# A decoder kernel with streamed experts: where the last gate's conditioning rows are loaded and summed, and when the first expert weights are requested

**Trace summary.** One profiled execution on the slowest core, in us unless ns is written; L12 is line 12 of the kernel. 1 busy time (PEld: TensorE's weight loads), 2 busy tenths in 40 slices (PEclk: granted clock), 3 DMA queues, 4 the chain that ended last, 5 costly groups with the idle time before them and its releaser, 6 DMA issues.

```text
span 1236.3 us, 25859 instructions
## 1 busy us (share of the span) xinstructions
PE 1146.2 (93%) x11020; PEld 625.6 (51%) x11020; DVE 548.2 (44%) x886; ACT 281.9 (23%) x482; POOL 67.1 (5%) x118
## 2 busy tenths in 40 slices
PE   1899879999998899799999999999999999999985
PEld 1789867778878898523333333333333333233322
DVE  6799888687757999740121121011201211210225
ACT  0556334334426664310010010000100100100100
POOL 2100000000112001010000000000000000000101
PEclk9999989999999999899999999999999999999998
DMA  9974777999965846999999999999999999999991
GB/s 337 311 259 137 277 251 290 340 359 392 359 204 161 283 151 213 403 408 385 411 399 411 411 398 413 412 396 412 410 391 412 404 399 408 395 402 411 412 397 65
DMA packets 156952, 423.08 MB, mean 342 GB/s; under 512 B 21052, under 2 KB 75104, under 8 KB 145568
## 3 DMA queue, kind: packets, MB, share of 16 engines
q1 hardware_dynamic: 146720, 395.16, 83.8%
q0 software_dynamic: 6080, 20.31, 4.5%
q10 hardware_dynamic: 4032, 5.90, 1.4%
HBM read 405.60 MB, written 15.73 MB: 341 GB/s over the span
## 4 chain that ended last, share of the span: by engine, by line
PE 54%; SPq 11%; DVE 6%; DMA 5%; issue 2%; ACT 1%; POOL 0%; DVEq 0%; ACTq 0%
PE bank L1363 27%; PE bank L1377 15%; SPq L487 4%; SPq L488 4%; PE bank L341 4%; PE bank L343 3%; PE bank L342 3%; DMA raw_w<-in_moe_w_down_dram 3%; SPq L497 2%; DVE u_low L1538 1%; DMA u_raw<-in_w_in_dram 1%; DMA raw_u<-in_ffn_w_up_dram 1%; DVE mod_acc L1527 1%; DVE score L1582 0%; PE bank L964 0%
## 5 line engine op out<-in xcount | busy, mean ns | idle before, releaser
L1363 PE MATMUL bank<-raw_w,xg 128*32 128x512 f32 (+1 forms) x4608 | 461.3, 559 | 7.3 <-DMA raw_w<-in_moe_w_up_dram 4.6
L1363 PEld LDWEIGHTS bank<-raw_w,xg 128*32 128x32 f32 x4608 | 154.3, 110 | 311.4 <-issue 303.3
L1914 DVE TENSOR_TENSOR he<-he,bank 128x256 f32<-128x256 f32 (+1 forms) x72 | 25.7, 384 | 527.4 <-ACT he L895 527.2
L1377 PE MATMUL bank<-raw_w,heT 128*32 128x512 f32 x2112 | 231.2, 592 | 2.7 <-DMA raw_w<-in_moe_w_down_dram 2.7
L895 ACT ACTIVATE he<-bank 128x256 f32<-128x256 f32 (+1 forms) x72 | 21.2, 367 | 577.9 <-PE bank L1363 577.9
L1377 PEld LDWEIGHTS bank<-raw_w,heT 128*32 128x32 f32 x2112 | 71.3, 110 | 156.2 <-issue 153.6
L1527 DVE SCALAR_TENSOR_TENSOR mod_acc<-mod_row,c_act,mod_acc 128x1024 f32<-128x1024 f32 x70 | 89.9, 1284 | 6.8 <-DVE mod_acc L1527 0.9
L341 PE MATMUL bank<-u_high,hT_H 128*128 128x256 f32 x256 | 75.2, 294 | 3.4 <-DVE u_low L1538 2.6
L343 PE MATMUL bank<-u_high,hT_L 128*128 128x256 f32 x256 | 72.4, 283 | 0.0
L342 PE MATMUL bank<-u_low,hT_H 128*128 128x256 f32 x256 | 72.4, 283 | 0.0
L341 PE MATMUL bank<-gu_H,hT_H 128*128 128x512 f32 x160 | 64.8, 405 | 0.0
(11 more groups left out here) (299 smaller groups left out, 1251.7 us busy)
## 6 DMA issues: line engine op xcount, KB each, us to landing
raw_w<-in_moe_w_down_dram SPq DMA_DIRECT2D x88, 1024.0 KB, 17.1
raw_w<-in_moe_w_gate_dram SPq DMA_DIRECT2D x128, 512.0 KB, 13.3
raw_w<-in_moe_w_up_dram SPq DMA_DIRECT2D x128, 512.0 KB, 15.5
mod_row<-in_w_mod_dram SPq DMA_DIRECT2D x80, 512.0 KB, 6.8
raw_w<-in_moe_w_gate_dram SPq DMA_DIRECT2D x64, 384.0 KB, 11.8
raw_w<-in_moe_w_up_dram SPq DMA_DIRECT2D x64, 384.0 KB, 13.8
u_raw<-in_w_in_dram SPq DMA_DIRECT2D x20, 1024.0 KB, 7.3
raw_d<-in_ffn_w_down_dram SPq DMA_DIRECT2D x11, 1024.0 KB, 10.8
```

The lines of the kernel that those rows point to most:

```text
L1363: last = mm(bank[g][32 * q:32 * q + 32, 0:2 * HALF[c]].rearrange("s (m j r) -> s m j r", m=2, r=64), xg[:, i, g, k, :], cols[:, :, :, 64 * ...
L1377: last = mm(bank[3 + g][32 * q:32 * q + 32, :], heT[(par + c) % 2][:, g, 2 * a + b, :], W[:, b, h * 512:(h + 1) * 512], start=(c == 0 and ...
L1914: V.tensor_tensor(h, h, bank[g][:, w:2 * w].rearrange("s (j c b) -> s j b c", b=2, c=32), ALU.mult).then_inc(s["m_hid"], 1)
```

**Old kernel.**

- median of three runs: 1241.91 us
- the profiled execution: 1238.05 us, span 1236.3 us
- TensorE (PE) busy: 1146.2 us, 93%
- VectorE (DVE) busy: 548.2 us, 44%
- ScalarE (ACT) busy: 281.9 us, 23%
- HBM read and written: 405.60 MB and 15.73 MB, 341 GB/s over the span
- gate-and-up matmuls of the experts (line 1363): 461.3 us, 4608 of them
- down matmuls of the experts (line 1377): 231.2 us, 2112 of them

**Reference program.**

```python
c_act = jax.nn.silu(c)
for l in range(DEPTH):
    mod = (c_act @ w_mod[l] + b_mod[l])[:, None, :]
    sh1, sc1, g1, sh2, sc2, g2 = jnp.split(mod, 6, axis=-1)
    h = x * (1.0 + sc1) + sh1
    y = hybrid_mixer(h, w_in[l], w_a2[l], b_a[l], gla_norm_g[l], w_out[l])
    x = layer_norm(DN_ALPHA * x + (1.0 + g1) * y, ln_g[l, 0], ln_b[l, 0])
    h = x * (1.0 + sc2) + sh2
    if l % 2 == 0:
        y = swiglu(h, ffn_w_gate[j], ffn_w_up[j], ffn_w_down[j])
    else:
        y = moe_swiglu(h, w_router[j], b_router[j], moe_w_gate[j], moe_w_up[j], moe_w_down[j])
    x = layer_norm(DN_ALPHA * x + (1.0 + g2) * y, ln_g[l, 1], ln_b[l, 1])
```

**Change tried.** The loads of rows 72 to 79 move from SyncE's queue to ScalarE's, behind the second mixer's layer norm, and the last four also wait for the tokens' rows to have been sent and for the tokens' gather. VectorE sums them behind the hidden rows of the experts' first chunk. TensorE's sum over the partitions (with a matrix of ones of its own) and the applying of the gate move to just before the last pair of experts. The first five of the eight slots of the experts' first chunk are requested once the mixer's values and its first `ycat` half are ready, the other three behind `yT_L` and row 71.

```diff
@@ -55,6 +55,7 @@
 ROWS = (PASSES * NE + 1) * SLOTS
 CLEAR_AT = (*range(5, 17), 17, 17, 18, 18, 19, 19, 20, 20, 21, 21, 22, 22)
 FREE = 8
+EARLY = 5
 LAST1, LAST2 = NE // 2 - 1, PASSES * NE // 2 - 1
 UNITC = 256
 ALPHA = (2 * DEPTH) ** 0.25
@@ -85,7 +86,7 @@
 FIRST_MOD = 2
 GATES = {2: 0, 9: 1, 10: 2, 11: 3}
 MOD_ROWS = [(m + FIRST_MOD, l, a, k) for m, (l, a) in enumerate(MODS) for k in range(KT)]
-ROWS_DENSE, ROWS_MIX1 = 24, 64
+ROWS_DENSE, ROWS_MIX1, ROWS_LAST = 24, 64, 72
 ROWS_AT_STEP = (0, 5, 5, 5, 5, 4, 4, 4, 4, 4, 0)
 MOD_AT_STEP = {3: 5, 5: 6, 6: 7, 8: 8}
 
@@ -97,7 +98,7 @@
 HF, YC = [HF0, HF1], [YC0, YC1]
 ROW_BUF = (YC + YC + YC + HF + [YC0, X0 + 4, X0 + 2, X0 + 3] + HF + [X0 + i for i in range(8)] + HF
            + (HF + YC) * 10
-           + YC + HF + [YC0, X0 + 6, X0 + 4, X0 + 5] + HF + [X0 + i for i in range(4)] + HF)
+           + YC + HF + [YC0, X0 + 6, X0 + 4, X0 + 5] + YC + HF + [X0 + i for i in range(4)])
 
 PT_BANK = (6, 7, 0, 1, 3, 0)
 TOKEN_BANK = {1: ((1, 2), (4, 5)), 2: ((0, 1), (2, 3)), 3: ((1, 2), (0, 3))}
@@ -286,6 +287,7 @@
         gate3_half = place("gate3_half", [P, 512], at=hfull_at + 6144)
         back = [[place(f"back{t}_{j}", [P, D], at=over + (32 + 8 * t + 4 * j) * 1024) for j in range(2)] for t in range(TT)]
         last_S = place("last_S", [P, GROUPS, T], at=hTH_at)
+        ones_last = place("ones_last", [P, P], at=hfull_at)
         y_last = place("y_last", [P, GROUPS, 512], at=hfull_at)
 
         score, dsel, prob, relu = [score0, score1], [dsel0, dsel1], [prob0, prob1], [relu_a, relu_b]
@@ -396,14 +398,12 @@
                         sp.wait_ge(s["mod_ps"], 1)
                     if n in (6, 66):
                         sp.wait_ge(s["proj"], mix * NU + U_KEYS + 1)
-                    if n in (12, 72):
+                    if n == 12:
                         sp.wait_ge(s["pv_ps"], 2 * mix + 2)
                     if n in (9, 69):
                         sp.wait_ge(s["at_ps"], 3 * mix + 3)
                     if n == 14:
                         sp.wait_ge(s["pv_ps"], 2)
-                    if n == 74:
-                        sp.wait_ge(s["yT_L"], 8)
                     if n == ROWS_DENSE:
                         sp.wait_ge(s["hT_L"], 4)
                         sp.wait_ge(s["f_gu"], 2)
@@ -429,7 +429,7 @@
                         .then_inc(w_ld[u % 4], 16)
 
             rows_after_unit = ({3: (0, 1), 4: (2, 3), 5: (4, 5), 8: (6, 7), 9: (8, 9, 10, 11), 15: (12, 13)},
-                               {5: (64, 65), 8: (66, 67), 9: (68, 69, 70, 71), 15: (72, 73)})
+                               {5: (64, 65), 8: (66, 67), 9: (68, 69, 70, 71)})
 
             def mixer_loads(l):
                 for u in range(NU):
@@ -468,20 +468,17 @@
             mixer_loads(1)
 
 
-            load_mod_rows(*range(74, len(MOD_ROWS)))
-
             mg, mu, md = moe_w_gate[0], moe_w_up[0], moe_w_down[0]
-            sp.wait_ge(s["yT_L"], 8)
 
             def slot_free(pr, n):
 
                 if not isinstance(pr, int) or pr or n >= NRAW - FIRST:
                     sp.wait_ge(s["m_used"], pr * PER_PAIR + FIRST + n - NRAW + 1 + FREE)
 
-            def load_gate_up(e, pr, n, c):
+            def load_gate_up(e, pr, n, c, tiles=range(KT)):
 
                 f = slice(CHUNK_AT[c], CHUNK_AT[c] + CHUNK_W[c])
-                for k in range(KT):
+                for k in tiles:
                     i = (FIRST + n + k) % NRAW
                     slot_free(pr, n + k)
                     sp.dma_start(raw_w[i][:, 0, 0:CHUNK_W[c]], mg[e, :, f].rearrange("(p b) f -> b p f", b=KT)[k]).then_inc(m_ld[i], 16)
@@ -511,7 +508,12 @@
                 expert_loads(pair * 2, pr, 0, pair * 2 + 1)
                 expert_loads(pair * 2 + 1, pr, 1, following)
 
-            load_gate_up(0, 0, -FIRST, 0)
+            sp.wait_ge(s["pv_ps"], 4)
+            sp.wait_ge(s["ycat"], 3)
+            load_gate_up(0, 0, -FIRST, 0, range(EARLY))
+            sp.wait_ge(s["yT_L"], 8)
+            sp.wait_ge(s["row_rd"], ROWS_LAST)
+            load_gate_up(0, 0, -FIRST, 0, range(EARLY, KT))
             sp.wait_ge(s["proj"], 2 * NU)
             last = NE // 2 - 1
             with sp.Fori(0, last) as pair:
@@ -920,8 +922,14 @@
                 A(xb[t][:, h * 512:(h + 1) * 512], bank[XB[t][h]][:], ACT.Copy).then_inc(s["xsplit"], 1)
             act.wait_ge(s["lg8"], 1)
             A(v2[:, 3, :], v2[:, 2, :], ACT.Exp).then_inc(s["expd"], 1)
+            act.wait_ge(s["x_ln"], 6)
+            for n in range(ROWS_LAST, len(MOD_ROWS)):
+                if ROW_BUF[n] == X0:
+                    act.wait_ge(s["sent"], 16 * 2 * TT)
+                    act.wait_ge(s["xg_ps"], GROUPS)
+                m, l, a, k = MOD_ROWS[n]
+                act.dma_start(mod_row[1][ROW_BUF[n]][:], w_mod[l, k * P:(k + 1) * P, a * D:(a + 1) * D]).then_inc(row_ld[ROW_BUF[n]], 16)
             silu_chunk(0, 0, 0)
-            act.wait_ge(s["sent"], 16 * 2 * TT)
 
             def act_expert(pr, par, ends):
 
@@ -991,7 +999,7 @@
                 else:
                     pe.wait_ge(s["hfull_a"], (ph - 1) * KT + 4 * t + kt - 3)
 
-            def gate_sum(m, banks):
+            def gate_sum(m, banks, ones=ones):
 
                 for h, b in enumerate(banks):
                     last = mm(bank[b][:], ones[:, 0:P], mod_acc[m % 2][:, h * 512:(h + 1) * 512], start=True, stop=True)
@@ -1212,9 +1220,6 @@
                             m = i + 1
                             pe.wait_ge(s["row_rd"], (m - 1) * KT)
                             sum_chunk(mod_acc[m % 2], bank[3 * t][:, 0:KT]).then_inc(s["mod_ps"], 1)
-                        elif l and t and i == 2:
-                            pe.wait_ge(s["row_rd"], len(MOD_ROWS))
-                            gate_sum(11, (0, 3))
 
             def gate_up(b, sH, sL, buf):
 
@@ -1311,7 +1316,6 @@
 
 
             transposed_tile(3, 0)
-            pe.wait_ge(s["modT"], 11)
             transposed_tile(3, 1)
 
             def tokens_back(i):
@@ -1409,6 +1413,8 @@
             with nc.Fori(0, n_last, engines=[pe.engine], hint_back_edge=True) as pr:
                 pe_expert(pr, 0, False, False)
                 pe_expert(pr, 1, False, False)
+            pe.wait_ge(s["row_rd"], len(MOD_ROWS) + 1)
+            gate_sum(11, (6, 7), ones_last)
             pe_expert(n_last, 0, True, False)
             pe_expert(n_last, 1, True, True)
             n_done = n_last * 2 + 2
@@ -1556,8 +1562,6 @@
                         conditioning(0, 4, bank[3][:, 0:KT]).then_inc(s["modT"], 1)
                         dve.wait_ge(s["modT"], 4)
                         norm_and_modulation(0)
-                if ph == 2:
-                    gate_apply(11, (0, 3), gate3_row)
                 for t in range(TT):
                     modulate(ph + 1, t)
                 if ph < 2:
@@ -1733,10 +1737,10 @@
                         low_unit(l, NIN + 1)
                 condition_rows(range(69, 72) if l else range(9, 12))
                 low_unit(l, NIN + 2)
-                condition_rows(range(72, 76) if l else range(12, 16))
+                condition_rows(range(0) if l else range(12, 16))
                 gate_apply(10 if l else 2, (1, 2), g_row)
                 low_unit(l, NIN + 3)
-                condition_rows(range(76, 80) if l else range(16, 24))
+                condition_rows(range(0) if l else range(16, 24))
                 if l == 0:
                     dve.wait_ge(s["mod_ps"], 3)
                     conditioning(0, 3, bank[0][:, 0:KT]).then_inc(s["modT"], 1)
@@ -1944,6 +1948,9 @@
                                            in1=a, op0=ALU.mult, op1=ALU.add).then_inc(s["m_acc"], 1)
 
             hidden_chunk(0, 0, 0)
+            condition_rows(range(ROWS_LAST, len(MOD_ROWS)))
+            dve.wait_ge(s["row_rd"], len(MOD_ROWS))
+            V.memset(ones_last[:], 1.0).then_inc(s["row_rd"], 1)
 
             def dve_expert(pr, par, ends):
 
@@ -1963,6 +1970,7 @@
                 dve_expert(pr, 1, False)
             n_done = n_last * 2 + 2
             V.memset(tick[:, 6:7], 0.0).then_inc(s["m_end"], 1)
+            gate_apply(11, (6, 7), gate3_row)
             dve_expert(n_last, 0, False)
             dve_expert(n_last, 1, True)
             for t in range(TT):
```

**Estimate beforehand.** It took a partly VectorE chain to bound the front, and TensorE and the weight stream, nearly equal, the experts. 9 us of stream less about 3 us for a gap moves the end about 6 us: 1236 us, range 1230 to 1243.

**After the run.** Run time stayed within half a per cent, up by 0.42%.

The changed kernel takes 1247.59 us (median of five runs, 1245.83 to 1249.33) against 1243.26 us for the kernel before in runs beside it. The ratio is 1.0042, with a 95% interval of 1.0028 to 1.0055 (the quotient of the two medians is 1.0035): slower by 0.42%, where 1236 us and 0.5% faster were forecast. The profiled execution took 1245.83 us, with a span of 1244.1 us. A profile is of one execution. That of the kernel before (1238.05 us) lies 3.9 us under the median of its runs (1241.91), that of the kernel after 1.8 us under, so the two profiles differ by 7.8 us where the ratio says 5.2.

What follows compares the result with a forecast made beforehand.

Steps and rivals of the forecast that it cites:

- the end is set by the stream: In the experts: TensorE (about 85 us per expert) and weight stream (399 to 412 GB/s) nearly equal; stream's start mostly sets the end.
- The head start of the stream, 9 us: Before the experts: requesting five slots at about 473 us moves about 3.6 MB more by 500 us, worth 9 us.
- The rows only change place: Eight rows (4.2 MB) come in when the 14 slots are full; about 3 us taken off for a gap at the last four.
- The front: Before the experts: output product 3.2 us earlier, gate's application (about 1.4 us) gone; TensorE starts the experts 4 to 5 us earlier.
- VectorE's ten microseconds: In the experts' first chunk: summing the rows costs VectorE about 10 us, fitting within TensorE's 20.81 us of matmuls.
- TensorE's sum for the gate: In the last pair of experts: two added matmuls, under 2 us, hidden while TensorE waits for weights.
- The other side: Experts: rows land late, VectorE delays the next hidden chunk, row traffic takes 10 us from the stream: about 1246 us; slower 0.12.

**Why the prediction was wrong.**

The forecast was 1236 us, faster by 0.5%, with 74% for faster; measured were 1247.59 us and a ratio of 1.0042 (1.0028 to 1.0055). The range of 1230 to 1243 us doesn't hold it.

**The main cause.** The kernel's end is set by the stream of expert weights, and the change lets less of it through before the experts run at full speed. It does so in two ways. The last gate's eight row loads (4.2 MB) were moved out of the mixer, where the DMA engines had room, into the first experts, where they run at over 400 GB/s. And ScalarE now waits for the tokens' scatter (the transfer that writes the tokens' rows to their slots) before it makes the first chunk's hidden rows, so TensorE pauses and frees no slots. Up to 600 us the changed kernel had moved 2.4 MB less than the one before, which is 5.9 us at 405 GB/s; its last weights landed 6.3 us later (1205.5 against 1199.2 us). With both taken out, waits and row transfers, the kernel measured 0.9981 of the time before (0.9961 to 1.0001), so the loss was gone. The wait alone, put into the kernel before, gave 1.0035 (1.0020 to 1.0050). With the waits taken out of the change and the rows' transfers kept it was 1.0084 (1.0054 to 1.0113); with seven eighths of the transfers out and the waits kept, 1.0019 (0.9999 to 1.0039). So the two don't add up. Leaving the rows out wins little when TensorE is late anyway (0.2%), and much when it isn't (1.0%).

**That the end is set by the stream** was right. TensorE's 85 us for an expert's 34.6 MB is 407 GB/s, which is what the engines give. The Trainium skill, "Perfetto Trace Analysis", section "Roofline", has a core that is alone on its memory bounded by its 16 DMA engines at about 435 GB/s in all; the trace agrees in kind, with 399 to 412 GB/s in the experts and a DMA share of 1.02.

**The head start of the stream, 9 us, was the step that failed.** I took the spare rate between 460 and 500 us as time won, 3.6 MB by 500 us. By then 1.6 MB more had been moved than before (188 and 354 GB/s against 139 and 322), and even this can't be won, since the stream may be only 14 slots (of 1 MB) ahead of TensorE. The last six of the 14 wait for the mixer's output product (502.19 us), and once the fourteenth is requested at about 509 us the next waits for the first matmuls on a slot (524.32). The engines moved 35 GB/s in 520 to 526 us, against 409 before. With the early request taken out of the change, the ratio was 1.0043 (1.0026 to 1.0060): no head start that the runs can show, where 9 us would be 0.7%. Before, the rows took the room ahead of the weights, and the weights behind them arrived just in time to fill all slots when TensorE began.

**"The rows only change place" was wrong.** I took off 3 us for a gap and let the rows come in while the 14 slots are full. They couldn't. The first four wait for `x_ln`, the norm that VectorE writes out only at 528.67 to about 531 us, not for the statistics at 505 us; they were issued from 531.19. The last four wait for the scatter as well as for the gather, until 544.3. By then the time with full slots and idle engines was over. As an estimate, 4.2 MB at 405 GB/s are 10.4 us; leaving out 3.7 of them brought the ratio from 1.0084 to 0.9981 where TensorE didn't pause, and from 1.0042 to 1.0019 where it did.

**The scatter ahead of the hidden rows was overlooked.** I named the wait for the gather and let go of the one beside it in the diff, for the scatter. ScalarE's queue is in order, so the first chunk's hidden rows waited too, though TensorE had done its part of them at 542.2. This is the timeline of ScalarE in the changed kernel (start, length, line):

```profile
531.19 14.89 ACTq L931 DMA_DIRECT2D mod_row<-in_w_mod_dram  x8
546.11 1.28 ACT L897 ACT_TABLE_LOAD   x1 [29.59 <-issue]
547.40 0.94 ACT L897 ACTIVATE he<-bank 128x256 f32<-128x256 f32 x3
```

The same step began at 544.73 before. TensorE was idle for 7.23 us instead of 2.04. Of the 5.2 us more, the scatter is the smaller part: it released ScalarE at 544.29, 2.1 us after TensorE was done. Issuing the last four rows took 1.8 us more, and ScalarE's load of its function table (`ACT_TABLE_LOAD`) 1.3; that had been done at 520.08 before, in an idle time. The second chunk then took 22.73 us instead of 20.81. In the kernel before with only the wait added the scatter cost 0.1 us at most; the table load made the pause 1.3 us longer, and the second chunk took 22.50 us.

**The front** was forecast 4 to 5 us earlier. The first token tile's product, now in two halves, ended at 496.8 instead of 500.7 us, and the experts began at 521.34 instead of 523.85. So the sums and the gate did leave the path, and 2.5 us came of it in that profile. Four variants of the changed kernel have the same front, and none had it: they began at 524.09, 525.43, 523.83 and 526.21 us. Three of them reached the token gather (48 matmuls) 1.0 to 1.6 us earlier than the kernel before, at 518.88 to 519.52 us against 520.48; the fourth ran some 2 us late from 471 us on. But the gather took 4.40, 5.35, 4.37 and 4.40 us instead of 2.80. The granted clock in 520 to 526 us was 0.80, 0.58, 0.82 and 0.72 there, and 1.00 in the profiles of before and after. The kernel before with only the wait added shows the slow gather too (4.12 us, granted clock 0.73), so it is not tied to the change, and the 2.5 us are partly the luck of one execution.

**VectorE's ten microseconds fitted**, though barely. The sums ran from 549.84 to 564.2, 14.3 us, since rows came late; the sums of the slot rows behind them ended at 569.6, and TensorE began its down matmuls at 572.1. Whether it would have waited for them, had it not been late itself, isn't shown. **TensorE's sum for the gate**, put at under 2 us and hidden, was that: it ran from 1063.3 to 1065.4 us, while the weights that TensorE needed next landed at 1086.3.

**The other side** was named almost as it came: the last rows late behind weights and tokens, and row traffic that takes 10 us from the stream, 1246 us. It was given 12%, since the head start was held to be real. That 1246 us lies so near 1247.59 is partly luck: it still had the head start in it, and blamed VectorE for the late hidden rows, where ScalarE's queue was late.

**What stays open.** With the waits taken out of the change it is slower (1.0084) than the change as it is (1.0042). The sum of bytes moved up to 600 us gives 2.1 of the 4.3 us by which the weights landed later, and 2.7 us of late start lie in it, 1.6 of them from the slower gather. That kernel also does TensorE's sum for the gate (1.91 us) in the middle of the last pair, where it stands in the chain that ended last; in the change it doesn't. The kernel with waits and row transfers both taken out has it there too, and measured 0.9981, so it is not likely to be a large part. Whether the gather is slower in every execution of that kernel wasn't tried.

**What to carry to other kernels.**

When a ring of slots feeds an engine that consumes as fast as the memory can deliver, count bytes up to the point where both run at full speed, and ask for every freed or added byte whether the ring can still take something then. Asking for weights earlier gives nothing once the ring fills before the consumer starts; other loads belong where the ring leaves the DMA engines idle, and their buffers must be free by then. A wait in an in-order queue holds all that stands behind it, the table load too: put a transfer with a late condition behind the work that others wait for. And measure two causes together as well as one by one: here the waits taken out alone won nothing (1.0084), and gained only with the transfers gone (1.0019 to 0.9981).

**What the runs showed of the hardware that was not expected.**

- TensorE's clock after a pause. In the changed kernel TensorE was idle for 7.23 us, from 542.2 to 549.4 us. The granted clock was 0.56 in 546 to 550 us and 0.72 in 550 to 556 us, so largely at the lower level, 1.2 GHz, and the chunk of 192 matmuls took 22.73 us. After a pause of 2.04 us in the kernel before, it stayed at 1.00 and the chunk took 20.81 us. After pauses of 3.38 us (the kernel before with the wait added) and 3.55 us (the change with an eighth of each row loaded) it was 1.00 in 546 to 550 us and 0.72 in 550 to 556 us, and the chunk took 22.50 us.

```profile
546.00:550.00 4.00, 0.62 (x4) 0.21 (x8) 2.18 (x7) 3.84 (x7) 0.00 (x0) 0.56 1.04 433
550.00:556.00 6.00, 6.00 (x44) 1.55 (x40) 4.40 (x4) 1.76 (x3) 0.00 (x0) 0.72 1.00 410
```

- Transfers of two queues share one set of engines. The last gate's rows on ScalarE's queue took a median of 15.1 us to land, beside the weights on SyncE's; the same eight rows had taken 4.8 us on SyncE's queue in the kernel before, ahead of the weights. The Trainium skill, "DMA: Bandwidth & Descriptors", section "Issuing engines are not separate DMA queues", says that transfers of all issuing engines run on the same 16 DMA engines and interleave. The trace agrees.

- A delay of TensorE of 3 us (in the kernel before with only the wait added: 3.38 us of idle time ahead of the second chunk, against 2.04 before, plus 1.7 us of slower matmuls), behind a start 1.4 us later, was enough to bring the stream from 395 to 369 GB/s over 54 us, though a weight transfer takes a median of 14 us from issue to landing.
